# A two-layer diffusion block with routed experts: the expert stage written out by heads, sums one head behind, fourteen row slots, attention scores in two row tiles

## Chip, core and metric

One core of a Trainium2 chip. The metric is the device time of one execution in microseconds. The kernel before has a median of 5883.22 us over 3 runs (5875.23 to 5889.23).

## What is computed

All data is float32. 512 latent tokens and 256 context tokens of width 1024 pass through two layers; the result is the 512 latent tokens. A layer has a token mixer (a full attention of 8 heads, a banded attention of 8 heads with a window of 128, a short convolution, gates, an output projection, a layer norm) and then an expert stage, `peer`, which has most of the time. Cut to what matters:

```python
def peer(h, w_pq, sub_keys, u_tab, v_tab):        # blocks of 128 tokens
    def blk(xb):
        q = (xb @ w_pq).reshape(PEER_BLOCK, PEER_HEADS, 2, half)     # 8 heads, 2 x 128
        s = jnp.einsum('thpd,hpnd->thpn', q, sub_keys)               # 128 keys for each half
        s1, i1 = lax.top_k(s[:, :, 0], PEER_TOPK)                    # 16
        s2, i2 = lax.top_k(s[:, :, 1], PEER_TOPK)
        cand = s1[..., :, None] + s2[..., None, :]                   # 256 sums
        top, pos = lax.top_k(cand, PEER_TOPK)
        expert = jnp.take_along_axis(cand_idx, pos, axis=-1)         # of 16384 experts
        g = jax.nn.softmax(top, axis=-1)
        u = jnp.take(u_tab, expert, axis=0)                          # rows of 1024
        v = jnp.take(v_tab, expert, axis=0)
        a = jax.nn.gelu(jnp.einsum('td,thkd->thk', xb, u)) * g
        return jnp.einsum('thk,thkd->td', a, v)
```

For each token and head, 16 rows of 4 KB are gathered from `u_tab` and 16 from `v_tab`. Layer 0 has 6 tiles of 128 tokens in this stage and layer 1 has 4 (the context tokens are not needed there), so there are 48 + 32 = 80 heads of tiles, and for each one 32 gathers of 128 rows, 512 KB each: 16.78 MB for a head, 1342 MB in all.

## The kernel before

The program runs these stages in turn: modulation vectors, projection, attention, merge, output projection with a norm, expert stage; then the same for layer 1. The modulation vectors of layer 1 (12 blocks of weights, 2 MB each, loaded by SyncE's queue) are made during the last tile of the expert stage of layer 0.

**Expert stage.** `PH = 8` heads, `TOPK = 16` experts, `GR = 4` experts in a group, `GROUPS = 4`, `LAG = 2`. The loops over tiles and over pairs of heads are hardware loops (`Fori`), so most of a tile is one body that is run again. The engines work on head i like this:

- GpSimd (`head`, L459): waits for the indices of head i (`idx_done`), copies them to a small tile (L462), and issues for each group four gathers of u rows (L470), then four of v rows (L478). There are `UR = 4` slots for u rows and `VR = 8` for v rows. A u gather waits until the dot of the group before has read its slot (`dots_done`), a v gather until TensorE has used its slot two groups before (`v_used`). All gathers are in one instruction stream, so a gather that waits holds back all that stand behind it.
- VectorE (`head`, L1330): for each group four dots (L1347, one row of each token against `h_cur` in PSUM, result in `dots`), then the coefficients of the group (L1353, gelu times gate). Between the groups stands the routing of head i + 2, in three lumps: `highest_of_keys` after the second group (L1392 to L1402), `highest_of_sums` after the third (L1410 to L1421), `experts` after the fourth (L1427 to L1455). Each tile also has the norm of the tile before in its head 0, and the modulated input of the next tile (`next_h`) in its head 6.
- ScalarE (L937): gelu of a group (L945), four diagonal matrices from the coefficients (L952), and between them the copies of queries and scores for head i + 2 (L807) and an exp for its gates (L978).
- TensorE (`head`, L720): first the query of head i + 2 (8 products of 256 columns), its two transposes and the two products with the keys, each waiting for ScalarE's copy of the one before, and then for each of the 16 rows two products of 512 columns, diagonal times v row, added up in two PSUM banks (`sum_group`). A product in float32 shows as two weight loads and two matmul records, all with line L498.
- SyncE's queue loads three rows of 1024 values, broadcast to 128 partitions, for each tile (`next_rows`, `g2_row`).

**Attention** (`attend`, L570). For one head of one tile of 128 queries, the query tile `qz` has 128 rows of which 64 are zero (it is cleared once, and `spread_q`, L1128, writes the live half), and the keys lie in both halves of the partitions. Scores are one product over the whole depth of 128: 512 + 256 columns for full attention, 384 + 256 for banded attention, 256 for context tiles. Then come the maximum (L1151), exp (L874), six (or five, or two) transposes (L603), copies (L1165, L807) and the products with the values. TensorE does scores of head h, a part of the convolution, values of head h - 2, transposes of head h - 1, in this order. There are 4 latent tiles of 16 heads in each layer, 128 heads, and 2 context tiles of 16 heads in layer 0.

## Time and profile before

| | |
|---|---|
| median of 3 runs | 5883.22 us |
| the profiled execution | 5911.18 us |
| its span | 5909.1 us |
| mean granted TensorE clock | 0.895 |
| TensorE matmul busy | 4678.4 us (79%) |
| VectorE busy | 3070.9 us (52%) |
| GpSimd busy | 2452.8 us (42%) |
| bytes moved by DMA | 1516.42 MB, mean 257 GB/s |
| expert stage, layer 0, first gather to end of the norm | 1170.9 to 3562.0 us |
| expert stage, layer 1, first gather to end of the norm | 4352.1 to 5906.0 us |

The profile page gives the busy time of each engine over the whole span, so it mixes stages with different limits; the stages have to be read one by one. "PEclk" is the share of TensorE's full clock that was granted: 1.0 is 2.4 GHz, 0.5 is 1.2 GHz, and values between are mixtures of the two over the stretch. "DMA share" is the time that packets took on the core's 16 DMA engines, as a share of the stretch; as packets may overlap at their ends, it can pass 1.00 a little.

### The profile page before, as it was taken

How to read it: one execution, taken by the hardware profiler on the slowest of the kernel's cores; microseconds unless marked ns; L12 is line 12 of the kernel's file. 1: busy time of each engine (PE TensorE's matmuls, PEld its weight loads, DVE VectorE, ACT ScalarE, POOL GpSimd, SP SyncE). 2: the span in 40 equal slices, each digit the busy share in tenths (PEclk: the TensorE clock that was granted, in tenths of full speed). 3: DMA queues.
4: the chain of work that ended last, by engine and by line, in shares of the span. 5: the costliest groups of instructions: out<-in, count | busy, mean ns of one | idle time of the engine just before them, and what ended most of it. 6: DMA issues, size and time to landing. Idle time of an engine off the chain costs nothing.

```text
span 5909.1 us, 57460 instructions
## 1 busy us (share of the span) xinstructions
PE 4678.4 (79%) x14856; PEld 2445.9 (41%) x14856; DVE 3070.9 (52%) x7394; ACT 1155.1 (20%) x2903; POOL 2452.8 (42%) x2657
## 2 busy tenths in 40 slices
PE   5999899877776777777776768999967777777776
PEld 3477555433333333333333333664433333333332
DVE  2544210466656666666565545441165665665664
ACT  0222200122222222222121111231011222222221
POOL 0000000066656666666665550000036666666665
PEclk7999999888888898888888888999988888898888
DMA  6000012399989999999989990001459999999998
GB/s 264 4 18 21 16 53 81 118 358 356 359 321 355 355 354 359 339 365 361 335 339 351 404 380 30 18 25 59 161 215 343 346 354 356 366 362 339 346 355 323
DMA packets 394181, 1516.42 MB, mean 257 GB/s; under 512 B 44744, under 2 KB 45384, under 8 KB 389960
## 3 DMA queue, kind: packets, MB, share of 16 engines
q0 software_dynamic: 368640, 1342.34, 60.0%
q1 hardware_dynamic: 25416, 172.73, 7.7%
q8 instruction: 40, 0.66, 0.0%
q14 instruction: 85, 0.70, 0.0%
HBM read 1512.70 MB, written 2.20 MB: 256 GB/s over the span
## 4 chain that ended last, share of the span: by engine, by line
PE 44%; issue 20%; DVE 10%; DMA 9%; another core or an unknown queue 7%; POOL 6%; ACT 3%; POOLq 1%; SPq 0%; DVEq 0%; ACTq 0%
PE ps L498 42%; DMA arena<-in_u_tab,ist 7%; DVE arena L1347 5%; POOL arena L478 4%; POOL arena L470 2%; PE ps L603 1%; ACT arena L952 1%; ACT arena L807 1%; DMA arena<-in_v_tab,ist 1%; DMA arena<-in_w_mod 0%; PE ps L748 0%; DMA arena<-in_w_qkv 0%; POOLq L266 0%; DVE mx L1151 0%
## 5 line engine op out<-in xcount | busy, mean ns | idle before, releaser
L498 PE MATMUL ps<-arena 128*128 128x512 f32 (+4 forms) x11968 | 4393.8, 527 | 536.4 <-issue 292.7
L498 PEld LDWEIGHTS ps<-arena 128*128 128x128 f32 x11968 | 2243.0, 202 | 2650.3 <-issue 2321.8
L1347 DVE CUSTOM_DVE_ANT_0 arena<-arena,ps 128x1024 f32<-128x1024 f32 x1280 | 1545.6, 1221 | 945.4 <-DMA arena<-in_u_tab,ist 823.2
L478 POOL DMA_INDIRECT arena<-in_v_tab,ist x1280 | 1207.3, 943 | 899.5 <-PE ps L498 371.2
L470 POOL DMA_INDIRECT arena<-in_u_tab,ist x1280 | 1224.7, 957 | 559.2 <-issue 421.9
L462 POOL COPY ist<-arena 128x16 uint32 x80 | 17.2, 215 | 1973.7 <-DVE arena L1450 1973.4
L952 ACT ACTIVATE arena<-ident,coef 128x128 f32<-128x128 f32 x1280 | 408.8, 390 | 707.7 <-DVE coef L1353 397.3
L807 ACT COPY arena<-ps 128x256 f32<-128x256 f32 (+3 forms) x518 | 220.7, 432 | 1280.8 <-remote 518.1
L748 PE MATMUL ps<-ident,arena 128*128 128x128 f32 x160 | 48.8, 402 | 476.8 <-ACT arena L807 319.0
L945 ACT ACTIVATE gl<-dots 128x4 f32<-128x4 f32 x320 | 65.8, 206 | 1642.3 <-issue 1040.6
L748 PEld LDWEIGHTS ps<-ident,arena 128*128 128x128 f32 x160 | 21.0, 184 | 508.8 <-ACT arena L807 339.0
L1271 DVE TENSOR_TENSOR arena<-arena,ps 128x768 f32<-128x768 f32 (+1 forms) x32 | 26.3, 822 | 370.3 <-PE ps L498 370.3
L1165 DVE COPY arena<-ps 128x384 f32<-128x384 f32 (+1 forms) x128 | 79.9, 624 | 212.4 <-PE ps L603 211.8
L1392 DVE MAX8 v<-arena 128x8 f32<-128x128 f32 x160 | 38.9, 285 | 286.4 <-ACT arena L807 260.1
L874 ACT ACTIVATE arena<-ps,nm 128x768 f32<-128x768 f32 (+2 forms) x160 | 123.7, 773 | 314.6 <-DVE nm L1155 167.9
L1151 DVE TENSOR_REDUCE mx<-ps 128x1 f32<-128x768 f32 (+2 forms) x160 | 127.7, 798 | 79.0 <-PE ps L498 76.5
L498 PE MATMUL ps<-arena,csilu 128*2 128x128 f32 x1536 | 82.0, 343 | 95.9 <-DMA arena<-in_w_mod 54.4
L924 ACT ACTIVATE arena<-ps 128x768 f32<-128x768 f32 (+1 forms) x48 | 33.8, 704 | 571.9 <-PE ps L498 571.9
L603 PE MATMUL ps<-ident,arena 128*128 128x128 f32 x768 | 113.7, 278 | 5.4 <-ACT arena L874 5.4
L1267 DVE TENSOR_TENSOR arena<-arena,ps 128x768 f32 (+1 forms) x16 | 13.1, 820 | 191.5 <-PE ps L498 191.5
L945 ACT ACT_TABLE_LOAD x86 | 110.3, 1283 | 1.5
L1347 DVE DVE_READ_ACCUMULATOR2_ANT dots<- 128x1 f32 x1280 | 106.1, 83 | 0.0
(116 smaller groups left out, 1883.9 us busy)
## 6 DMA issues: line engine op xcount, KB each, us to landing
arena<-in_w_mod SPq DMA_DIRECT2D x24, 2048.0 KB
arena<-in_w_gb SPq DMA_DIRECT2D x48, 768.0 KB, 4.2
arena<-mods SPq DMA_DIRECT2D x42, 512.0 KB, 6.7
arena<-in_u_tab,ist POOLq DMA_INDIRECT x1280
arena<-in_v_tab,ist POOLq DMA_INDIRECT x1280
arena<-in_w_qkv SPq DMA_DIRECT2D x2, 6144.0 KB, 22.3
arena<-in_w_conv SPq DMA_DIRECT2D x24, 512.0 KB, 3.4
arena<-in_w_out SPq DMA_DIRECT2D x2, 4096.0 KB, 13.5
```

The costliest lines, as they stand in the source:

```text
L470: nc.gpsimd.indirect_dma_start(ur[:, k, :], None, u_rows, bass.IndirectOffsetOnAxis(ap=ist[b][:, q * GR + k:q * GR + k + 1], axis=0)).then ...
L478: nc.gpsimd.indirect_dma_start(vr[:, GR * (q % 2) + k, :], None, v_rows, bass.IndirectOffsetOnAxis(ap=ist[b][:, q * GR + k:q * GR + k + 1] ...
L498: return nc.tensor.matmul(o, lhsT, rhs, start=first, stop=last, skip_group_check=True)
L603: m = nc.tensor.transpose(bank(4 + j // 4, (j % 4) * P, (j % 4 + 1) * P), pr[h % 2][:, j * P:(j + 1) * P], ident[:])
L748: m = nc.tensor.transpose(bank(6, (2 + k) * P, (3 + k) * P), q_sb[:, k, :], ident[:])
L807: nc.scalar.copy(o, i).then_inc(s[name], 1)
L874: nc.scalar.activation(pr[h % 2][:, first * P:TOK], ps[:, o + first * P:o + TOK], ACT.Exp, bias=nm[:, h:h + 1], scale=SCALE, accum_out=sum ...
L945: nc.scalar.activation(gl[:, q % 2, :], dots[:, q % 2, :], ACT.Gelu).then_inc(s["gelu_done"], 1)
L952: nc.scalar.activation(dg[:, GR * (q % 2) + k, :], ident[:], ACT.Copy, scale=coef[:, q % 2, k:k + 1]).then_inc(s["diag_done"], 1)
L1151: ch.inc(v.reduce_max(mx[:, h:h + 1], ps[:, o + first * P:o + TOK], AX))
L1165: v.tensor_copy(pts[h % 2][:, first:4, :].rearrange("p a b -> p (a b)"), bank(4, first * P, BW)).then_inc(s["pta_done"], 1)
L1347: v.tensor_tensor_reduce(ur[:, k, :], ur[:, k, :], h_cur, 1.0, 0.0, ALU.mult, ALU.add, dots[:, q % 2, k:k + 1]).then_inc(s["dots_done"], 1)
```

## The change

- **GpSimd**: no copy of the indices. Gathers go row by row: u row k of head i, then v row k of head i - 1. `UR = 6`, so 14 slots in all; u gathers wait for the dot six rows before, v gathers for the sum eight rows before.
- **VectorE**: after every single dot stands one of 16 `route_step`s of head i + 2 (the same operations as before, cut in 16). The coefficients of all 16 rows of head i - 1 are one instruction, after the second dot of head i. The norm of the tile before is cut up over rows 3 to 7 of head 1 and 3 to 5 of head 2, the next input over rows 4 and 5 of head 3.
- **ScalarE**: one gelu for 16 rows, and 16 diagonals in one go.
- **TensorE**: query of head i + 3 (`LEAD = 3`), sums of head i - 1 rows 0 to 3, transposes, rows 4 to 7, products with the keys, rows 8 to 11, rows 12 to 15. The first product of a tile clears the banks itself; the product with `zeros` is gone.
- The loops of the expert stage are gone on all engines; everything is written out. The five rows for the tiles (`rows5`) are loaded once for each kind of token.
- **Attention**: `spread_q` writes the live query rows into both halves of `qz` (four copies in place of two, no clearing). Scores are two products of depth 64: the low half of the partitions with the first part of the keys, the high half with the rest, into two banks.

```diff
-UR, VR = 4, 8
-GR = 4
-GROUPS = TOPK // GR
+UR, VR = 6, 8
 LAG = 2
+LEAD = 3
...
-            def head(i, i_idx, b):
...
+            def gather_u(i, k):
+                row = TOPK * i + k
+                if k == 0:
+                    need(pool, "idx_done", i + 1)
+                if row >= UR:
+                    pool.wait_ge(s["dots_done"], row + 1 - UR)
...
+            def gather_v(i, k):
+                row = TOPK * i + k
+                if row >= VR:
+                    pool.wait_ge(s["v_used"], row + 1 - VR)
...
+                for i in range(heads + 1):
+                    for k in range(TOPK):
+                        if i < heads:
+                            gather_u(i0 + i, k)
+                        if i > 0:
+                            gather_v(i0 + i - 1, k)
...
-                    q = qz[branch][:, h, :]
-                    if branch == 0:
-                        if lat:
-                            mm(bank(o), q, kT[:, g, 0:BW])
-                        m = mm(bank(o + 1, 0, 2 * P), q, kT[:, g, BW:TOK])
+                    low, high = ((slice(64 * half, 64 * half + 64), qz[branch][64 * half:64 * half + 64, h, :]) for half in range(2))
+                    if branch == 0 and lat:
+                        mm(bank(o, P, BW), low[1], kT[low[0], g, 0:3 * P])
+                        m = mm(bank(o + 1, 0, 3 * P), high[1], kT[high[0], g, 3 * P:TOK])
+                    elif lat:
+                        mm(bank(o + 1, 0, 2 * P), high[1], kT[high[0], g, 6 * P:8 * P])
+                        m = mm(bank(o, P, BW), low[1], kT[low[0], g, ds(t * P, 3 * P)])
...
+                for i in range(heads + 1):
+                    t, h = divmod(i, PH)
+                    j = i + LEAD
+                    if j < heads:
+                        query(i0 + j, j % PH, n0 + j // PH)
+                    if i > 0:
+                        sums(i0 + i - 1, 0, 4)
+                    if j < heads:
+                        turn_query(i0 + j)
+                    if i > 0:
+                        sums(i0 + i - 1, 4, 8)
+                    if j < heads:
+                        key_scores(i0 + j, j % PH)
+                    if i > 0:
+                        sums(i0 + i - 1, 8, 12)
+                    if h == PH - 1 - LEAD and t + 1 < live[l]:
+                        turn_h(n0 + t + 1)
+                    if i > 0:
+                        sums(i0 + i - 1, 12, TOPK)
...
+                for i in range(heads + 1):
+                    t, h = divmod(i, PH)
+                    if i > 0:
+                        diagonals(i0 + i - 1)
+                    if i + LEAD < heads:
+                        copy_scores(i0 + i + LEAD)
...
+                    if i + LAG < heads:
+                        exp_top(i0 + i + LAG)
+                    if i < heads:
+                        gelu(i0 + i)
...
+                for i in range(heads):
+                    t, h = divmod(i, PH)
+                    if h == 0:
+                        tile_begins(n0 + t)
+                    for k in range(TOPK):
+                        dot(i0 + i, k)
+                        if k == 1 and i > 0:
+                            coefficients(i0 + i - 1)
+                        if i + LAG < heads:
+                            route_step(i0 + i + LAG, l, k)
+                        if h == 1 and t > 0:
+                            if k == 3:
+                                ends_read(l, t - 1)
+                            elif 5 <= k <= 7:
+                                norm_stats(tile_of(t - 1), fx, k - 5)
```

## Rows read from the trace of the kernel before

**Rows 1.** The page: bytes moved in 40 slices, and the queue of the gathers
```profile
GB/s 264 4 18 21 16 53 81 118 358 356 359 321 355 355 354 359 339 365 361 335 339 351 404 380 30 18 25 59 161 215 343 346 354 356 366 362 339 346 355 323
q0 software_dynamic: 368640, 1342.34, 60.0%
```

**Rows 2.** Busy time by stretch: PE, PEld, DVE, ACT, POOL, then clock, DMA share, GB/s
```profile
1170.00:3146.00 1976.00, 1470.26 (x3542) 707.27 (x3541) 1229.73 (x3106) 421.39 (x1117) 1246.43 (x1343) 0.87 0.93 349
4352.00:5884.00 1532.00, 1130.19 (x2726) 539.24 (x2725) 939.07 (x2360) 320.96 (x860) 978.73 (x1054) 0.87 0.93 352
```

**Rows 3.** Groups of GpSimd from 1170 to 3146 us
```profile
L470 POOL DMA_INDIRECT arena<-in_u_tab,ist x652 | 623.8, 957 | 259.2 <-issue 212.5 <-DVE dots L1347 28.0 <-POOL ist L462 11.9
L478 POOL DMA_INDIRECT arena<-in_v_tab,ist x651 | 614.7, 944 | 470.4 <-PE ps L498 189.8 <-issue 183.9 <-remote 75.1
```

**Rows 4.** Waits from 1170 to 3146 us: total, times, longest
```profile
DVE arena L1347 <- DMA arena<-in_u_tab,ist: 386.0, 209, 7.9
ACT arena L807 <- remote: 293.0, 41, 16.0
```

**Rows 5.** One lapse: the stretch 1630 to 1640 us, and the timeline before it
```profile
1630.00:1640.00 10.00, 10.00 (x22) 4.35 (x21) 8.42 (x29) 1.96 (x7) 3.21 (x4) 0.83 0.32 91
1623.89 0.94 POOL L470 DMA_INDIRECT arena<-in_u_tab,ist  x1 [0.30 <-issue]
1627.46 0.37 ACT L807 COPY arena<-ps 128x256 f32<-128x256 f32 x1 [16.00 <-remote]
1634.46 0.94 POOL L478 DMA_INDIRECT arena<-in_v_tab,ist  x1 [9.63 <-PE ps L498]
```

**Rows 6.** Full stretches: one of 20 us, and that of the 2 MB blocks
```profile
2260.00:2280.00 20.00, 19.58 (x46) 8.28 (x44) 15.12 (x44) 5.93 (x14) 13.37 (x15) 1.00 1.03 419
3222.00:3452.00 230.00, 174.21 (x1082) 84.97 (x1083) 123.79 (x336) 38.09 (x102) 119.42 (x130) 0.86 1.00 401
```

**Rows 7.** Timeline of the start: routing of one head, first gathers, first dots
```profile
1159.62 0.49 DVE L1392 MAX8 v<-arena 128x8 f32<-128x128 f32 x2 [11.91 <-ACT arena L807]
1169.57 0.23 DVE L1455 TENSOR_SCALAR arena<-te,tsum 128x16 f32<-128x16 f32 x1
1170.94 1.15 POOL L470 DMA_INDIRECT arena<-in_u_tab,ist  x1 [1.08 <-issue]
1181.65 1.22 DVE L1347 CUSTOM_DVE_ANT_0 arena<-arena,ps 128x1024 f32<-128x1024 f32 x1
1182.80 1.22 DVE L1347 CUSTOM_DVE_ANT_0 arena<-arena,ps 128x1024 f32<-128x1024 f32 x1
...
4352.07 0.96 POOL L470 DMA_INDIRECT arena<-in_u_tab,ist  x1 [0.91 <-POOL ist L462]
```

**Rows 8.** Timeline of the ends of both expert stages
```profile
3542.66 1.22 DVE L1347 CUSTOM_DVE_ANT_0 arena<-arena,ps 128x1024 f32<-128x1024 f32 x1
3544.90 8.81 PE L498 MATMUL ps<-arena 128*128 128x512 f32 x16 [5.89 <-ACT arena L952]
3560.80 1.23 DVE L1300 TENSOR_TENSOR x_all<-x_all,arena 128x1024 f32<-128x1024 f32 x1
...
5904.82 1.22 DVE L1300 TENSOR_TENSOR x_all<-x_all,arena 128x1024 f32<-128x1024 f32 x1
```

**Rows 9.** Timeline, weight loads of the sums at the two levels of the clock
```profile
2200.27 0.19 PEld L498 LDWEIGHTS ps<-arena 128*128 128x128 f32 x1 [0.24 <-issue]
2215.97 0.34 PEld L498 LDWEIGHTS ps<-arena 128*128 128x128 f32 x1 [0.52 <-issue]
```

**Rows 10.** Attention: a latent tile and a context tile by stretch, TensorE's timeline
```profile
435.00:520.00 85.00, 81.07 (x432) 59.67 (x432) 39.09 (x77) 23.90 (x55) 0.00 (x0) 1.00 0.06 19
607.00:640.00 33.00, 24.44 (x142) 17.02 (x142) 13.84 (x43) 14.92 (x51) 0.00 (x0) 0.96 0.00 1
443.52 4.46 PE L498 MATMUL ps<-arena 128*128 128x512 f32 x20
447.81 0.82 PE L603 MATMUL ps<-ident,arena 128*128 128x128 f32 x6
```

More of the change, by code:

```diff
@@ L766, in tile @@
-            def tile(n, last=False, mod=False):
-                for h in range(2):
-                    head(PH * n + h, h, h + LAG, n, True, True, n if h == 0 else None)
-                with pe.Fori(1, PH // 2 - 1) as r:
-                    for b in range(2):
-                        h = 2 * r + b
-                        head(PH * n + h, h, h + LAG, n, True, True, mod=(r - 1, b) if mod else None)
-                for h in range(PH - 2, PH):
-                    head(PH * n + h, h, h + LAG - PH, n + 1, True, not last, turns=not last and h == PH - 2)
@@ new lines, in sums @@
+            def sums(i, lo, hi):
+                n, h = divmod(i, PH)
+                for k in range(lo, hi):
+                    row = TOPK * i + k
+                    opens = h == 0 and k == 0
+                    if opens:
+                        need(pe, "f_read", n)
+                    pe.wait_ge(v_in[row % VR], 16 * (row // VR + 1))
+                    pe.wait_ge(s["diag_done"], row + 1)
+                    mm(bank(0), dg[:, k, :], vr[:, row % VR, 0:BW], opens, True)
+                    mm(bank(1), dg[:, k, :], vr[:, row % VR, BW:D], opens, True).then_inc(s["v_used"], 1)
@@ L783, in peer @@
             def peer(l):
                 n0 = n_tiles[l]
+                i0, heads = PH * n0, PH * live[l]
                 pe.wait_ge(s["wpq_in"], 16 * (l + 1))
                 pe.wait_ge(s["keys_in"], 16 * (l + 1))
-                for h in range(LAG):
-                    head(PH * n0 + h, h, h, n0, False, True, turns=h == 0)
-                with pe.Fori(0, live[l] - 1) as t:
-                    tile(n0 + t)
-                tile(n0 + live[l] - 1, True, l == 0)
+                turn_h(n0)
@@ L984, in tile, with diagonals @@
-            def tile(n, norm=None, last=False):
-                for h in range(2):
-                    head(PH * n + h, True, True, None, norm if h == 0 else None)
-                with act.Fori(1, PH // 2 - 1) as r:
-                    for b in range(2):
-                        head(PH * n + 2 * r + b, True, True)
-                for h in range(PH - 2, PH):
-                    head(PH * n + h, True, not last, n + 1 if not last and h == PH - 2 else None)
+            def diagonals(i):
+                act.wait_ge(s["coef_done"], i + 1)
+                for k in range(TOPK):
+                    if i > 0 and k in (0, TOPK // 2):
+                        act.wait_ge(s["v_used"], TOPK * (i - 1) + k + TOPK // 2)
+                    nc.scalar.activation(dg[:, k, :], ident[:], ACT.Copy, scale=coef[:, k:k + 1]
+                                         ).then_inc(s["diag_done"], 1)
@@ L995, in peer @@
                 norm0 = 2 * n0 + live[l]
-                for h in range(LAG):
-                    head(PH * n0 + h, False, True, n0 if h == 0 else None)
-                tile(n0)
-                with act.Fori(1, live[l] - 1) as t:
-                    tile(n0 + t, norm0 + t - 1)
-                tile(n0 + live[l] - 1, norm0 + live[l] - 2, True)
+                copy_hT(n0)
+                copy_scores(i0)
+                copy_scores(i0 + 1)
+                exp_top(i0)
+                copy_scores(i0 + 2)
@@ new lines, in _, with tile_begins, dot @@
+            h_cur = ps[:, 2 * BW:4 * BW]
+            def tile_begins(n):
+                need(dve, "hn_done", n + 1)
+                ch.inc(v.tensor_copy(h_cur, hn))
+                ch.wait()
+            def dot(i, k):
+                row = TOPK * i + k
+                u = ur[:, row % UR, :]
+                dve.wait_ge(u_in[row % UR], 16 * (row // UR + 1))
+                v.tensor_tensor_reduce(u, u, h_cur, 1.0, 0.0, ALU.mult, ALU.add,
+                                       dots[:, i % 2, k:k + 1]).then_inc(s["dots_done"], 1)
@@ L1459, in tile @@
-            def tile(n, t, l, norm=None, last=False, mod=False):
-                tile_begins()
-                for h in range(2):
-                    head(PH * n + h, h, h + LAG, True, True, l, *(((n, t), norm) if h == 0 else ()))
-                dve.sem_inc(s["v_turn"], 1)
-                with ch.loop(1, PH // 2 - 2, 2 * R_CHAIN) as r:
-                    for b in range(2):
-                        h = 2 * r + b
-                        head(PH * n + h, h, h + LAG, True, True, l, mod=(r - 1, b) if mod else None)
-                for h in range(PH - 2, PH):
-                    head(PH * n + h, h, h + LAG - PH, True, not last, l,
-                         turns=(n + 1, t + 1) if not last and h == PH - 2 else None)
```

622 lines of the change are left out of this document (270 added, 352 removed).

## The prediction

> **What bounds the kernel now.** I read the page first, for the stages. Its line of bytes moved shows two plateaus near 350 GB/s, slices 9 to 24 and 31 to 40, which are the two expert stages; the gathers' queue alone is 60% of sixteen DMA engines over the whole span [rows 1]. So two thirds of the time go to stages in which 1342 MB have to come in, and there the question is how full the DMA engines are. Next I read the busy times by stretch. From 1170 to 3146 us, before the weights of the next layer join in, the DMA share is 0.93 at 349 GB/s; in layer 1 it is 0.93 at 352 GB/s. TensorE is busy 74%, VectorE 62%, GpSimd 63% [rows 2]. DMA is the bound, and 7% of it lies idle. The first stretch holds 652 + 651 gathers [rows 3], 1303 / 32 = 40.7 heads, thus 1976 / 40.7 = **48.5 us for a head**; layer 1 has 1532 / 32 = **47.9 us**.
>
> Where do the 7% go? VectorE waits 386 us for u rows, GpSimd 190 us for TensorE before v gathers, and ScalarE 293 us, 41 times, for something that the profile calls remote [rows 3, 4]. One lapse shows how these hang together. ScalarE stands still for 16.00 us before a copy at 1627.46. The scores come late, TensorE can't start its sums, v slots stay taken, and GpSimd, which had issued at 1623.89, issues nothing until 1634.46; from 1630 to 1640 the DMA share is 0.32 [rows 5]. Everything stands in one order with little cover: u rows have four slots that come free and fill in one lump, and whatever delays sums or dots by more than some 6 us empties the queue. When it is full, share is 1.00 to 1.03 [rows 6].
>
> **The price of a full queue.** Both stretches give the rate at share 1.00: 349 / 0.93 = 375 and 352 / 0.93 = 378 GB/s. At 376 a head is 16.78 MB / 376 = **44.6 us**, 1.394 us a gather. Its ends: a stretch of 20 us had share 1.03 and 419 GB/s [rows 6]; 44.6 / 1.03 = 43.3 us is my low end, as the stretch of 20 us had few slow packets and its 40 us a head can't be kept up. If 4% stay idle, 46.5 us is the high end. I take 44.6, because over 230 us with a second source in the queues the share was 1.00 [rows 6], and the change gives a source of that kind: 14 slots, row by row.
>
> **Do the other engines fit into 44.6 us?**
> - GpSimd: 0.94 us plus 0.30 us before each gather [rows 5], 32 x 1.24 = 39.7 us, and the copy of the indices is gone. It fits, as the tightest. Moved past it: u row k now stands ahead of v row k of the head before, so a late sum also holds back u rows; the six u slots are 6 x 2.79 = 16.7 us of round trip, the eight v slots 22.3 us.
> - VectorE: dots follow each other by 1.145 us [rows 7], 16 are 18.3 us; the routing of one head runs from 1159.62 to 1169.80, 10.2 us [rows 7]. With the norm and the next input (about ten passes of 1.22 us for a tile, 1.5 us a head) this makes 30 us. In rows: 1.9 us against one u row in 2.79 us, and the worst row (dot, norm pass, routing step) some 4 us, which the slots cover.
> - TensorE: a weight load and the gap behind it give 0.43 us a record at the full clock and 0.86 us at half [rows 9]. Four records a row, 64 for a head: 27.5 us, and the query (16 records of half the width, 3.4 us), transposes and keys (1 us): 32 us. It fits at any granted share above 32 / 44.6 = 0.72; it has 0.87 now [rows 2].
> - ScalarE: busy 421 us of 1976 [rows 2]. It now does all 16 diagonals ahead of the copies of head i + 3. These are needed only a head later, so that is hidden; if the cover were gone, each head would wait about 16 x 0.3 = 5 us.
> - At the first rows of a tile the sums wait until the norm of the tile before has read the banks, now after row 3 of head 1. The v rows wait about 4 x 2.79 = 11 us, half of the round trip of 22.3 us; nothing is lost. If it were, 8 tiles x some 5 us = 40 us.
> - The loads of rows (three of 0.5 MB a tile, 1% of the bytes) mostly go: 0.4 us a head, kept as reserve.
>
> **The sum for the expert stages**, each from its first gather to the end of its norm.
> - Start. Only u rows flow during head 0. First gather to first dot is 1181.65 - 1170.94 = 10.7 us [rows 7]; then VectorE sets the pace, 18.3 + 10.2 us, and some 2 us for waits within steps: 41 us.
> - Steady: 47 and 31 heads of 44.6 us, 2096 and 1383 us.
> - Weights of layer 1: in the 230 us at share 1.00 GpSimd issued some 126 gathers, counted by its 130 busy instructions less 4 copies [rows 6]; 126 x 1.394 = 176 us, so 54 us belong to the 12 blocks.
> - End. The sums lie a head behind. After the last dot come 1.1 us to the first sum, 64 records x 0.43 = 27.5 us plus 1.9 us at the lower clock (8.81 us for 16 records instead of 6.9 [rows 8]), then the norm from 3553.7 to 3562.0, 8.3 us: 38.8 us. Before, it was 18.2 us, so this is a loss of 20.6 us in each layer.
>
> Layer 0: 41 + 2096 + 54 + 38.8 = 2230 us against 3562.0 - 1170.9 = 2391 us [rows 7, 8]: -161. Layer 1: 41 + 1383 + 38.8 = 1463 against 5906.0 - 4352.1 = 1554 us: -91. Together **-252 us**.
>
> **Attention.** A latent tile of layer 0 has TensorE busy 81 of 85 us at clock 1.00 [rows 10]: each microsecond of TensorE that goes is a microsecond of the tile. 20 records between two groups of transposes take 4.3 us, from 443.52 to 447.81 [rows 10]. By columns (0.43 us for 512) the scores are 4 records: 2 x 0.43 + 2 x 0.215 = 1.28 us (full) and 2 x 0.32 + 2 x 0.215 = 1.07 us (banded). After: 384 + 384, or 384 + 256. No row shows two products in different row halves of the array. If they run fully side by side, 0.64 us are left, saving 0.64 and 0.43, mean 0.53 us on 128 heads: -68 us. If nothing overlaps, the columns are as many as before: 0. If the array has to run empty at each change of its division, twice a head, I bound it by one weight load of 0.19 us [rows 9]: +0.38 x 128 = +49 us. I take the case between: records leave in order, and the two records of one product lie on the same rows, so only the second of the first product and the first of the second overlap. That leaves 3 x 0.32 = 0.96 and 0.215 + 0.64 = 0.86 us, saving 0.32 and 0.21, 0.27 x 128 = **-34 us**. Here the Trainium skill speaks against the change: its page TensorEngine Tiling (Array Packing), Key Properties, says that changing the tiling mode drains TensorE, and every head changes it twice. By that rule alone the term would be my upper end, +49. The two more copies a branch (0.42 us each) stand on VectorE, which is busy 39 of 85 us [rows 10]: nothing. The 32 context heads wait on a chain of engines, TensorE busy 24 of 33 us [rows 10]: nothing.
>
> Sum: -252 - 34 = -286 us. The profiled execution would go from 5911 to 5625 us. It lay 28 us above the median of the runs, so for the median I say 5883 - 286 = **5597 us**.
>
> **Rivals.**
> 1. *The rate has its own ceiling near 350 GB/s*, and the 7% are only how random rows look. I set it at 359 GB/s, where two of the full slices of layer 0 stand [rows 1]: 16.78 MB / 359 = 46.7 us a head, 78 heads x 2.1 = +164 us on my sum, 5761 us. Against it: 401 GB/s over 230 us and 419 over 20 us [rows 6]. The page DMA: Bandwidth & Descriptors of the Trainium skill, Where 436 GB/s comes from, has such a rule: for transfers between HBM and SBUF the HBM side binds at about 358 GB/s. The trace disagrees with it by its 401. Chance 0.06.
> 2. *The lapses stay*: the lockstep moves but a head keeps 48.5 and 47.9 us. Then only start and end count: 41 + 47 x 48.5 + 54 + 38.8 - 2391 = +22, 41 + 31 x 47.9 + 38.8 - 1554 = +11, with attention -34: 5882 us, no change. For it: ScalarE's remote waits have a cause that I don't see in a row. Against: sums are now a head late, so a wait of 16 us stays within the slots. Chance 0.04.
> 3. *Slower: TensorE becomes the bound at the half clock.* Sums would come one row in 2.79 us with a gap of about 1.1 us each, instead of bursts of 16 records. If the grant fell below 32 / 48.2 = 0.66, it would cost more than is won; at 0.50 a head is 64 us, 78 x 19.4 = +1513 us, 7110 us. For it: gaps everywhere. Against: the context tiles have such gaps, TensorE busy 74%, at clock 0.96 [rows 10], and a late TensorE has no gaps. Chance 0.06.
> 4. *The row tiles don't overlap*: 5631 us with the rest as forecast; inside my case.
>
> **The numbers.** My case has 0.84, the rivals 0.06, 0.04, 0.06. Its own ends: 43.3 us a head (-101) with full overlap (-34) is 5462; 46.5 us (+148) with drained arrays (+83) is 5828. Both ends at once are unlikely; 5480 to 5750 holds 8 in 10; rival 1 lies just above it and rival 2 outside. A measurement of this kernel can tell about 0.2%, 12 us, from no change. Faster by over 0.2%: 0.84 + 0.06 = 0.90 less 0.01 for bad ends, 0.89; within: 0.04; slower: 0.07.
>
> **What would show it.** Right: DMA share 0.99 or more and 370 to 380 GB/s in the expert stages; a head in 44 to 45.5 us; VectorE waiting for u rows at most rows; GpSimd at 0.9 of its time; no stretch of 10 us with share under 0.5 after head 0; 29 us of sums after the last dot; latent tiles of attention 4 us shorter. Wrong: TensorE's clock under 0.75; GpSimd waiting for TensorE in every head; score records that start one after the other; the share still at 0.93.

## The result and the profile after

The changed kernel takes **5760.18 us** (median of 10 runs, 5756.08 to 5766.30) against 5891.23 us of the kernel before (10 runs, 5860.00 to 5929.62): ratio 0.9779, 95% interval 0.9755 to 0.9804, faster by 131 us. The forecast was 5597 us, its range ended at 5750. The profiled execution took 5763.89 us, its span 5762.2 us, 146.9 us less than the span before. All times here and below are of undisturbed executions; a single one, of half_rows, took 8711 us and is left out.

Busy time by stretch, columns as in [rows 2]:
```profile
1170.00:3146.00 1976.00, 1520.61 (x3669) 678.94 (x3670) 1229.18 (x3148) 395.75 (x1034) 1291.29 (x1362) 0.93 0.94 364
4260.00:5720.00 1460.00, 1115.76 (x2646) 495.13 (x2646) 896.27 (x2269) 281.99 (x746) 956.91 (x1011) 0.92 0.94 364
5699.00:5719.00 20.00, 15.43 (x32) 5.23 (x31) 9.83 (x16) 0.00 (x0) 14.99 (x16) 1.00 1.02 415
606.00:672.00 66.00, 58.28 (x259) 42.72 (x259) 21.32 (x65) 24.78 (x79) 0.00 (x0) 0.50 0.00 0
```
The share of the DMA engines went from 0.93 to 0.94 and not to 1.00; TensorE's clock rose from 0.87 to 0.93. The third row is a stretch in which nothing disturbs: 16 gathers in 20 us, 415 GB/s, share 1.02. At that pace both GpSimd and the DMA engines are full, so this row alone can't say which of them sets it. The fourth is for later: three half tiles of context attention at clock 0.50, where the kernel before stood at 0.90 over as long a stretch (0.96 in the shorter one of [rows 10]).

The groups of GpSimd from 1230 to 3146 us, as in [rows 3]:
```profile
L459 POOL DMA_INDIRECT arena<-in_v_tab,idx x661 | 626.0, 947 | 461.6 <-issue 175.7 <-remote 118.4 <-PE ps L480 116.7
L449 POOL DMA_INDIRECT arena<-in_u_tab,idx x660 | 625.9, 948 | 202.9 <-issue 185.3 <-PE ps L480 10.4 <-DVE dots L1310 5.8
```
1321 gathers are 41.3 heads in 1916 us: **46.4 us a head** (before 48.5, forecast 44.6); layer 1, by its first and last issue, has 1478.7 / 32 = 46.2 us. The sum for the expert stages, first gather to end of the norm: layer 0 from 1170.9 to 3476.9, 2306 us (before 2391, forecast 2230); layer 1 from 4259.9 to 5759.1, 1499 us (before 1554, forecast 1463). So -85 and -55 us instead of -161 and -91; all that lies outside is -7 us instead of -34.

**Where the rest of a head goes.** The waits of the same stretch:
```profile
ACT arena L785 <- remote: 582.9, 45, 27.8
DVE arena L1310 <- DMA arena<-in_u_tab,idx: 488.3, 414, 7.9
POOL arena L459 <- remote: 118.4, 36, 5.7
POOL arena L459 <- PE ps L480: 116.7, 47, 8.0
```
ScalarE's remote waits, which I had seen in [rows 4] without a cause, did not go: 583 us instead of 293. GpSimd issues a gather every 1.245 us, but once in some 20 gathers the next comes only after about 5 us; all 66 such pauses stand before a v row. Against a steady pace of 1.245 us, the 1261 gathers that the kernel before issued between 1230 and 3146 us have 248 us of long pauses (72 over 1.5 us) and 98 us of small ones; the 1321 of the changed kernel have 243 us (66) and 25 us. Per head (39.4 and 41.3 of them) the small ones fell from 2.5 to 0.6 us, the long ones from 6.3 to 5.9. That is the gain: the copy of the indices and the small waits went, 1.9 us a head. The long pauses, which the forecast meant to win, are still there.

One of them, from the timeline (TensorE, ScalarE, GpSimd):
```profile
1526.05 5.44 PE L480 MATMUL ps<-arena 128*128 128x512 f32 x20 [0.52 <-DMA arena<-in_v_tab,idx]
1531.69 7.33 PE L480 MATMUL ps<-arena 128*128 128x512 f32 x16 [0.20 <-issue]
...
1531.14 4.78 ACT L921 ACTIVATE arena<-ident,coef 128x128 f32<-128x128 f32 x16 [4.87 <-issue]
1545.78 0.37 ACT L785 COPY arena<-ps 128x256 f32<-128x256 f32 x1 [9.86 <-remote]
...
1546.21 0.69 PE L715 MATMUL ps<-ident,arena 128*128 128x128 f32 x2 [7.20 <-ACT arena L785]
...
1541.02 0.94 POOL L449 DMA_INDIRECT arena<-in_u_tab,idx  x1 [0.30 <-issue]
1546.62 0.94 POOL L459 DMA_INDIRECT arena<-in_v_tab,idx  x1 [4.67 <-remote]
```
Read the second group against the first. ScalarE's copy of the queries at 1545.78 waits for one thing alone, the last product of the query, and that is the last of the 20 records that end at 1531.5: 14 us earlier. GpSimd's v row at 1546.62 waits for the first of the sums in the 16 records from 1531.69; its last record starts at 1533.05. TensorE had done its work, its semaphore increments had not arrived. (An increment is the step by which one engine's semaphore tells another that an instruction is done.) The trace records their arrival: those of the four sums, whose last records start at 1533.05, 1534.77, 1536.48 and 1538.42, come in at 1545.83, 1545.89, 1545.94 and 1546.00, in one burst. A burst can be found without the timeline (two or more increments of TensorE within 0.12 us), and the age of its oldest increment says how long they were **held**. Between 1230 and 3146 us: before 43 bursts, held 8.2 us in the mean; changed kernel 53 bursts, 13.0 us. Not every arrival is in the trace (604 of some 790 in this stretch), so each is paired with the latest product that fits, and a mean is good to about 1 us. In the attention stages, where GpSimd issues nothing, there is no burst. Bursts aside, 383 of the 604 arrivals are over 1 us late. About four fifths of the query's increments arrive in or just behind a pause of GpSimd, though only about a quarter of its products end then.

So there are two questions: is it really not the DMA rate that sets the head, and what do the held increments wait for?

### The profile page after: what moved, and what is told of

Same layout as the page of the kernel before. It is cut to its first block, busy times and chain, and to the rows that moved or that the text cites. A ratio compares the mean times of both kernels' runs of the same rounds, so it can differ in the third digit from the quotient of the medians.

```text
span 5762.2 us, 50012 instructions
## 1 busy us (share of the span) xinstructions
PE 4682.1 (81%) x14880; PEld 2318.0 (40%) x14880; DVE 2964.4 (51%) x7190; ACT 1070.6 (19%) x2651; POOL 2427.9 (42%) x2576
## 4 chain that ended last, share of the span: by engine, by line
PE 42%; issue 18%; DMA 11%; POOL 11%; another core or an unknown queue 8%; DVE 6%; ACT 3%; POOLq 0%; SPq 0%; DVEq 0%; ACTq 0%
PE ps L480 40%; POOL arena L459 6%; DMA arena<-in_u_tab,idx 5%; POOL arena L449 5%; DMA arena<-in_v_tab,idx 4%; DVE arena L1310 2%; ACT arena L921 2%; PE ps L587 2%; ACT arena L785 1%; DMA arena<-in_w_mod 0%; DMA arena<-in_w_qkv 0%; POOLq L447 0%; DVE arena L1132 0%; DVE mx L1118 0%
## 5 line engine op out<-in xcount | busy, mean ns | idle before, releaser
L480 PE MATMUL ps<-arena 128*128 128x512 f32 (+7 forms) x12032 | 4432.5, 528 | 750.6 <-issue 288.3
L480 PEld LDWEIGHTS ps<-arena 128*128 128x128 f32 (+1 forms) x12032 | 2119.3, 200 | 2979.5 <-issue 2101.5
L449 POOL DMA_INDIRECT arena<-in_u_tab,idx x1280 | 1215.0, 949 | 2388.8 <-DVE idx L1387 1982.6
L459 POOL DMA_INDIRECT arena<-in_v_tab,idx x1280 | 1209.4, 945 | 922.1 <-issue 353.1
L921 ACT ACTIVATE arena<-ident,coef 128x128 f32<-128x128 f32 x1280 | 384.5, 387 | 486.4 <-issue 217.9
L941 ACT ACTIVATE gl<-dots 128x16 f32<-128x16 f32 x80 | 17.3, 216 | 763.3 <-issue 635.0
L480 PEld LDWEIGHTS ps<-arena,csilu 128*2 128x2 f32 x1536 | 54.2, 106 | 160.2 <-issue 141.0
L587 PEld LDWEIGHTS ps<-ident,arena 128*128 128x128 f32 x768 | 95.7, 160 | 14.1 <-ACT arena L853 10.5
L1243 DVE TENSOR_TENSOR arena<-ps,arena 128x1024 f32<-128x1024 f32 x20 | 24.4, 1218 | 148.9 <-PE ps L480 144.9
```

Source lines behind the costliest of these rows:

```text
L449: nc.gpsimd.indirect_dma_start(ur[:, row % UR, :], None, u_rows, bass.IndirectOffsetOnAxis(ap=idx[:, at:at + 1], axis=0)).then_inc(u_in[ro ...
L459: nc.gpsimd.indirect_dma_start(vr[:, row % VR, :], None, v_rows, bass.IndirectOffsetOnAxis(ap=idx[:, at:at + 1], axis=0)).then_inc(v_in[ro ...
L480: return nc.tensor.matmul(o, lhsT, rhs, start=first, stop=last, skip_group_check=True)
L587: m = nc.tensor.transpose(bank(4 + j // 4, (j % 4) * P, (j % 4 + 1) * P), pr[h % 2][:, j * P:(j + 1) * P], ident[:])
L921: nc.scalar.activation(dg[:, k, :], ident[:], ACT.Copy, scale=coef[:, k:k + 1]).then_inc(s["diag_done"], 1)
```

## The experiments

All are edits of the changed kernel. They were measured in five sessions, in which the kernel before had medians from 5910 to 5981 us. Two kernels that differ from the changed one in nothing that matters gave 5760.7 and 5759.8 us, in the session in which the kernel before took 5910. I therefore compare times within the family, and give each ratio to the kernel before with its interval. That the changed kernel stays at 5760 us in the sessions with 5970 us (no_turn, every16_ctx, att_before, slots_8_6) and 5981 us (both) was not measured. One caution more: with the code of attention untouched, the latent tiles of layer 0 took 82.0 us in some kernels and up to 84.9 in others (three tiles 246.1 or 253.5 us). The tiles of 82.0 us have a granted clock of 1.00, those of 84.9 us one of 0.96. Why the same code got another clock is not shown. It moves the time by about 10 us, and I draw nothing from less.

**1. v slots that don't wait for TensorE** (v_free): 6171 us, 1.0419 (1.0379 to 1.0459).
```
-                    pool.wait_ge(s["v_used"], row + 1 - VR)
+                    pool.wait_ge(v_in[row % VR], 16 * (row // VR))
...
-                    mm(bank(0), dg[:, k, :], vr[:, row % VR, 0:BW], opens, True)
+                    mm(bank(0), dg[:, k, :], x_all[:, TILES - 1, 0:BW], opens, True)
```


> Left out: the sums read a resident tile instead of the v rows; the v rows are fetched all the same, and a v slot comes free when its own gather has landed. Theory A (GpSimd empties the queue each time it has to wait for TensorE's increments of the v slots): GpSimd no longer waits for TensorE, so a head falls from 46.3 towards GpSimd's own issue time, 32 x 1.245 = 39.8 us, at 415 GB/s or more; 78 heads x 5 to 6 us less, 5290 to 5400 us. Rival B (the rate has a ceiling of its own near 365 GB/s): the head stays at 46 us, about 5760 us. Theory A in the trace: the pauses of 4 to 5 us before v gathers are gone. If TensorE's increments are held up as long as GpSimd issues without a pause, then q copies of ScalarE come later than now (waits of over 16 us), and pauses appear before u rows instead, where a head's indices come late: about 5600 us.

The sums read a tile that is always there, in both products of a row, so that a v slot has no reader; the v rows still come. It was slower by 411 us, though GpSimd had one wait less. The waits of ScalarE and GpSimd's groups, 1230 to 3146 us:
```profile
ACT arena L785 <- remote: 801.5, 44, 36.3
ACT arena L785 <- issue: 271.0, 21, 34.9
```
```profile
L459 POOL DMA_INDIRECT arena<-in_v_tab,idx x593 | 570.1, 961 | 187.9 <-issue 180.6 <-DVE dots L1310 6.9 <-remote 0.3
L449 POOL DMA_INDIRECT arena<-in_u_tab,idx x592 | 564.0, 953 | 595.4 <-DVE dots L1310 348.8 <-issue 164.0 <-remote 82.7
```
The pauses before v rows are gone (187.9 us is the gap of 0.30 us, 593 times), as theory A said; but the increments are now held for 26.5 us in the mean, 38.5 at most, so copies, routing and coefficients come late and the pauses stand before u rows: 595 us idle, of which the gap is 178 us. The last sentence of the expectation had the mechanism, but with 5600 us it expected a gain where 411 us were lost. GpSimd's freedom to run on is what does the harm.

**2. Half the bytes** (half_rows): 5747 us, 0.9723 (0.9685 to 0.9761).
```
-            u_rows = u_tab.rearrange("l e d -> (l e) d")
+            u_rows = u_tab.rearrange("l e (c d) -> (l e c) d", c=2)
-                    ur[:, row % UR, :], None, u_rows, ...
+                    ur[:, row % UR, 0:BW], None, u_rows, ...
```


> Left out: only 2 KB of each gathered row is fetched (rows of 512 floats of other addresses), dots go over these 512, both halves of a sum read the same 512. GpSimd issues as many gathers as before, the bytes are halved. If TensorE's increments are held up by the load on the DMA engines: they arrive at once, no pauses, a head takes GpSimd's 39.8 us, in all 5250 to 5300 us. If they are held up by GpSimd's issuing as such: pauses of 4 to 5 us every 20 to 28 gathers stay, a head takes about 45 us, in all 5650 to 5720 us.

```profile
1230.00:3146.00 1916.00, 1506.35 (x3621) 686.50 (x3624) 841.43 (x3011) 389.84 (x1013) 1270.29 (x1327) 0.90 0.62 185
L459 POOL DMA_INDIRECT arena<-in_v_tab,idx x664 | 633.6, 954 | 443.9 <-issue 185.2 <-remote 162.0 <-PE ps L480 48.0
```
The v rows are halved in the same way, and a dot reads only the 512 values that came, so VectorE has less to do as well (841 us busy of 1916). This is the decisive run. The DMA engines are busy 62% at 185 GB/s, the last packet of a gather ends 3.2 us after its issue instead of 5.6, and the kernel is as fast as with all the bytes: 1327 gathers in the stretch against 1321, 54 bursts held for 15.1 us, pauses as before. That is 27 us above the 5650 to 5720 us that I had expected for this case. From one gather to the next are 1.254 us in the median: with half the bytes the pace is the same, so it is GpSimd's own. DMA was not the bound, and its load is not what holds the increments. Nor is it the number of gathers in flight: 3.2 us at this pace are between two and three, where the changed kernel has four to five.

**3. Slots divided otherwise** (slots_4_10: 5782 us, 0.9775 (0.9745 to 0.9806); slots_8_6: 5811 us, a single execution).
```
-UR, VR = 6, 8
+UR, VR = 4, 10
```


> 4 u slots and 10 v slots instead of 6 and 8. Theory A with the hold lasting until GpSimd stops: GpSimd can run two v rows further before it stops, so TensorE's increments are held for 14.1 + 2 x 2.5 = 19 us, the number of pauses falls from one in about 24 gathers to one in about 28, and each costs as much as now: 0.5 to 1 us a head less, about 5700 us. If the hold has a length of its own (14 to 16 us): it is covered by ten v slots (25 us), pauses mostly go, a head takes 41 to 44 us, 5400 to 5600 us. Rival: four u slots are too few for the round trip, the u rows come late, and the time rises to 5800 us or more.

> 8 u slots and 6 v slots. Holds were 8.2 us in the kernel before, 13.0 with 8 v slots issued row by row, 16.8 with 10, and 26.5 where v slots came free by themselves. If a hold lasts until GpSimd runs out of v slots, six slots give 13.0 - 2 x 2.2 = 9 us and more frequent pauses, one in about 16 to 20 gathers: 47 to 48 us a head, 5800 to 5900 us. If u slots limit instead, holds stay at 13 us.

Held: 8.9 us with 6 v slots, 13.0 with 8, 16.8 with 10, 26.5 where they come free by themselves. The hold has no length of its own: it lasts until GpSimd runs out of slots and stops. Both were a little slower. With ten v slots the long pauses fell from 243 to 232 us, but the small waits rose from 25 to 45, as only four u slots are left. With six v slots GpSimd stops more often: 77 pauses, 268 us.

**4. Breaks in the issuing.** GpSimd clears four columns after every fourth or eighth gather (rest4: 5760.7 us, 0.9746 (0.9700 to 0.9792); rest8: 5759.8 us, 0.9736 (0.9689 to 0.9782)); a gather that waits for the landing of the one 4, 5 or 6 before it (window4: 6327 us, 1.0693 (1.0641 to 1.0745); window5: 5804 us, 0.9822 (0.9773 to 0.9872); window6: 5782 us, 0.9788 (0.9738 to 0.9837)); the same as window4, but for one gather in eight (every8: 5973 us, 1.0113 (1.0070 to 1.0156)).
```
+                        if k % 4 == 3:
+                            pool.wait_ge(s["rested"], rests[0])
+                            nc.gpsimd.memset(rest[:, 0:4], 0.0).then_inc(s["rested"], 1)
+                            rests[0] += 1
```
That is rest8, and this every8:
```
+                back = row - 2
+                if back >= 0 and k % 4 == 0:
+                    pool.wait_ge(u_in[back % UR], 16 * (back // UR + 1))
```


> One small memset of GpSimd after every fourth gather; a copy of that kind put 0.83 us between two gathers in the kernel before, so the issue pace becomes (4 x 1.245 + 0.83) / 4 = 1.45 us a gather, 46.5 us a head. Theory C (TensorE's increments wait for a break in GpSimd's issuing, and a short one is enough): they are held for some 5 us instead of 13 to 14, the pauses of 4 us before v gathers go, and the head takes 46.5 us: the time stays near 5760 us. If a short break is not enough: the pauses stay on top, 46.5 + 6 us a head, 6150 us or more.

> The same after every eighth gather: 1.35 us a gather, 43.2 us a head. Theory C: increments are held for at most 10 us, which eight v slots cover (20 us), so the pauses go: 78 heads x 3 us less, about 5520 to 5580 us. If a short break is not enough: pauses stay, 43.2 + 6 us a head, 5950 us.

> GpSimd issues a gather only when the gather four before it has landed. At the steady latency of 5.5 us from issue to last packet that gives 5.5 / 4 = 1.38 us a gather or a little more, 44 to 46 us a head, with GpSimd standing still for a moment before each gather. Theory C: the moments are enough, TensorE's increments are held for under 3 us, no pauses: 5650 to 5760 us. If only a stop of some 4 us releases them: holds of 14 us stay and the head takes 50 us, 6050 us.

> GpSimd issues a gather only when the gather five before it has landed. With a window of four nothing was held, but a gather took 1.64 us, 6.6 us for four. Theory C (TensorE's increments wait as long as GpSimd issues at its full pace of 1.245 us; where each issue has a moment of rest behind it they come at once): with five in flight a gather takes 6.6 / 5 = 1.32 us, a head 42.2 us, no holds: 78 heads x 4 us less than the changed kernel, about 5450 us; at 1.38 us a gather, 44 us a head, 5590 us. If the rest is too short for the increments to pass, the holds of 13 us come back, with their pauses: 5760 us or a little more.

> The same with a window of six. Six times 1.245 us is 7.5 us, over the 6.1 us from issue to landing, so GpSimd rests only where a landing is late: theory C says that the holds of 13 us and the pauses of 4 us stay, 5760 us. If any bound on the gathers in flight is enough, 5450 to 5600 us.

> Only one gather in eight waits for the landing of the gather four before it; at 6.1 us from issue to landing that is one stop of some 1.2 us in 10 us, so 1.39 us a gather, 44.6 us a head. If one short stop in ten us lets TensorE's increments pass, they are held for at most 10 us, the slots cover it, the pauses go: about 5620 us. If only a stop of about 4 us does: the holds stay, and the stops come on top: 5850 us.

The memsets made no break at all: GpSimd's timeline of the second shows them inside the gap.
```profile
1506.52 0.93 POOL L462 DMA_INDIRECT arena<-in_v_tab,idx  x1 [0.30 <-issue]
1507.44 0.12 POOL L476 MEMSET rest<- 128x4 f32 x1
1507.75 0.94 POOL L452 DMA_INDIRECT arena<-in_u_tab,idx  x1 [0.19 <-issue]
```
The next gather starts 1.23 us after the last as ever, so these two runs tell nothing of the theory (and serve as the repeats above). The waits for landings are real breaks:
```profile
L463 POOL DMA_INDIRECT arena<-in_v_tab,idx x584 | 555.1, 950 | 416.9 <-DMA arena<-in_u_tab,idx 341.9 <-issue 44.9 <-DVE dots L1314 28.3
L451 POOL DMA_INDIRECT arena<-in_u_tab,idx x584 | 547.2, 937 | 396.6 <-DMA arena<-in_v_tab,idx 347.4 <-PE ps L484 35.0 <-issue 11.7
```
And two gathers of every8, from its timeline:
```profile
1507.68 0.94 POOL L462 DMA_INDIRECT arena<-in_v_tab,idx  x1 [0.30 <-issue]
1510.76 0.94 POOL L452 DMA_INDIRECT arena<-in_u_tab,idx  x1 [2.14 <-issue]
```
The groups are those of window4: each gather has 0.7 us of idle time in the mean, 1.64 us a gather. In every8 the stops shown are 2.1 to 2.8 us long. In both there is **not one burst** in 1916 us, and ScalarE's list of waits has no remote entry at all; clocks 0.97 and 0.96. With five in flight 43 bursts were left (11.7 us), with six 52 (13.2 us). Nor is any increment late alone: of 646 and 533 recorded arrivals none comes over 1 us after its product. As window5 and window6 wait for landings too and have their bursts, it is the rest that does it and not the wait. A stop of some 2.5 us every 10 us is enough.

In every8 the increments don't wait for the next stop either: those of products in the middle of eight gathers at full pace arrive at once. So the hold must take time to set in. I sorted the arrivals by how long GpSimd had been issuing, since its last stop, when the product ended. A stop is where the next gather starts over 2.2 us after the last; products that end within one are left out:
```
late by over 1 us, of all    0 to 10 us    10 to 15 us    over 15 us
before                        24 of 229     41 of 64      166 of 174
changed                       40 of 197     40 of 71      263 of 269
half_rows                     24 of 162     75 of 93      288 of 293
every8                         0 of 437      0 of 1          -
no_turn                      158 of 274     72 of 101     221 of 226
```
In the changed kernel most increments still pass during the first 10 us, some eight gathers, and almost none behind 15 us. Stops 10 us apart stay below that; the one stop in sixteen gathers further down does not. It is no fixed time: in no_turn more than half are late within the first 10 us.

But each rest is paid from the same account: every8 has no holds and 331 us of stops against the 243 us of pauses that it removed. The expected 5450 to 5760 us were wrong because I had counted stops of 1.2 us in every8, a window of four as 1.38 us a gather and a window of five as a steady 1.32 us.

**5. GpSimd's own increments, and rare stops** (no_turn: 5740 us, 0.9613 (0.9555 to 0.9670); every16_ctx: 5798 us, 0.9715 (0.9671 to 0.9759)).
```
-                pool.sem_inc(s["pool_turn"], 1)
```


> GpSimd no longer increments its own semaphore (which nobody waits for) ahead of each gather. If the steady stream of GpSimd's own increments is what holds up TensorE's: the holds of 13 us and the pauses of 4 us go, a head takes 40 to 42 us, about 5400 us. If it is the gathers' issuing itself: holds and pauses stay; the gap of 0.30 us between gathers may get a little shorter, 5700 to 5760 us.

> One gather in sixteen waits for the landing of the gather four before it, and the context tiles score with one product over 128 rows as in the run before. With one stop in eight (2.1 to 2.8 us each) nothing was held and a head took 48.6 us. One in sixteen gives (16 x 1.245 + 2.5) / 16 = 1.40 us a gather, 44.9 us a head, if the holds, at most 20 us long, are just covered by eight v slots: 78 heads x 1.4 us less than the changed kernel plus 20 us of the context tiles, about 5630 us. If holds of 13 to 16 us still run into the pauses in between: no gain from the stops, 5740 to 5780 us.

The line went out of both gathers, that of u rows and that of v rows. Without GpSimd's own increments there are 72 bursts, held 12.3 us, and as many pauses stay (70, 226 us), and the heads take 47.0 and 46.1 us against 47.3 and 46.2 (first to last gather, blocks of weights included): 20 us less, half of it within the 10 us from which I draw nothing. They are not the cause. One stop in sixteen, with the context tiles of ctx_dup (below), left 48 bursts, held 10.5 us, on top of the stops: nothing won.

**6. Attention** (ctx_one: 5772 us, 0.9757 (0.9728 to 0.9787); ctx_dup: 5741 us, 0.9723 (0.9673 to 0.9773); att_before: 5793 us, 0.9711 (0.9653 to 0.9770)).
```
-                        mm(bank(o, 3 * P, BW), low[1], kT[low[0], g, ctx0:ctx0 + P])
-                        m = mm(bank(o + 1, 0, P), high[1], kT[high[0], g, ctx0 + P:ctx0 + 2 * P])
+                        m = mm(bank(o + 1, 0, 2 * P), low[1], kT[low[0], g, ctx0:ctx0 + 2 * P])
```
That is ctx_one; ctx_dup has instead, with the scale halved for these tiles (as queries and keys stand in both halves, the sum is doubled),
```
+                        m = mm(bank(o + 1, 0, 2 * P), qz[branch][:, h, :], kT[:, g, ctx0:ctx0 + 2 * P])
```


> The scores of the context tiles as one product of 64 rows and 256 columns instead of two of 128 columns in two row tiles; the latent tiles stay in two row tiles. If the change between row tiles with short products is what makes the context tiles slow (88 instead of 68 us, at clock 0.50): they go back to 68 us at clock 0.9 or more, 2 x 20 = 40 us less in layer 0, about 5720 us. If the duplicated queries (more copies of VectorE) are the cause: no change, 5760 us.

> The scores of the context tiles as one product over all 128 rows (queries and keys stand in both halves, so the sum is doubled and the scale halved), 256 columns, nothing else changed. With one product of 64 rows the context tiles took 99 us for four half tiles at clock 0.50, against 88 in the changed kernel and 68 before. If products of 64 rows are what the clock falls for: clock 0.9 or more, 68 us, so 20 us less than the changed kernel, 5740 us. If the clock falls whatever the rows: about 90 us or more, 5765 us.

> The attention of the kernel before in the changed kernel: one product over 128 rows with zeroed halves, all tiles. From the two profiles: the latent tiles of layer 0 lose 3 us each (12 us), those of layer 1 1.3 us (5 us), the context tiles win 20 us in all. So 5760 + 17 - 20 = 5757 us. The forecast's term of 34 us for the row tiles would give 5794 us.

66 us of the context tiles, of ctx_one and of ctx_dup:
```profile
597.00:663.00 66.00, 60.30 (x188) 38.12 (x187) 20.30 (x63) 21.90 (x70) 0.00 (x0) 0.50 0.00 0
```
```profile
588.00:654.00 66.00, 47.57 (x269) 32.89 (x267) 29.71 (x90) 29.52 (x100) 0.00 (x0) 0.92 0.00 0
```
From the first context half tile to the end of the last they take 69.1 us before, 88.1 in the changed kernel, 99.4 with one product of 64 rows, 69.3 with one over 128 rows. So it is not the change of row tile between the two products but the 64 rows: with them the granted clock of this stretch is 0.50, with 128 rows 0.92; ctx_one and ctx_dup differ in nothing else but the scale. ctx_one was 12 us slower than the changed kernel, where I had expected a gain of 40 if the change of row tile were the cause. The latent tiles, which use 64 rows too, have no such fall: 1.00 in layer 0 of the changed kernel, 0.93 to 0.95 in three of the four tiles of layer 1. att_before, which has the attention of the kernel before in all tiles, was 33 us slower than the changed kernel, not 3 us faster as I expected. Its first gather came 2 us earlier, 11 us more went between the two expert stages (8 of them in attention of layer 1), and 21 in the expert stages, where nothing was edited. What those 21 us are was not settled; this is one of the kernels of the session with 5970 us.

**7. The two repairs together** (both): **5727.91 us** (5721.67 to 5732.69), 0.9574 (0.9531 to 0.9618).

> The context tiles' product over 128 rows together with GpSimd's unused increments left out. The two act in different stages: 20 us in attention (context tiles 69 instead of 88 us) and about 20 us in the expert stages (a head in 47.0 and 46.1 us). So 5760 - 20 - 20 = 5720 us. If the gain of either was only another layout of the program (latent tiles of layer 0 came at 82.0 or 84.5 us in kernels with the same attention), 5725 to 5745 us.

32 us under the changed kernel and better than either alone (5741 and 5740 us), though in another session. 19 us are the context tiles (69.3 us); the rest, 11.5 us in the heads of layer 0 and 2.6 in layer 1, is near those 10 us.

By stage, from the issue times of the gathers (us; held: mean age of the oldest increment of a burst):
```
kernel        time    48 heads  32 heads  held  bursts
before        5891    2370.9    1532.9     8.2   43
changed       5760    2272.1    1478.7    13.0   53
half_rows     5747    2261.3    1473.7    15.1   54
v_free        6171    2474.6    1641.6    26.5   34
slots_4_10    5782    2278.7    1490.3    16.8   47
slots_8_6     5811    2314.2    1503.6     8.9   60
window4       6327    2618.9    1715.9     -      0
window5       5804    2301.9    1485.1    11.7   43
every8        5973    2395.0    1559.9     -      0
no_turn       5740    2257.4    1473.9    12.3   72
both          5728    2260.6    1476.1    12.6   76
```

## Why the prediction was wrong

- **The failed step: "DMA is the bound", and with it 44.6 us for a full queue.** I read 0.93 of a resource as the bound and divided by the missing 7%. The undisturbed stretch runs at GpSimd's pace, 2 x 1.245 = 2.49 us a row, 39.8 us a head, and half_rows shows that half the bytes leave the time as it is. A head is 39.8 us plus pauses: 46.4 - 39.8 = 6.6 us. The steady term missed by 47 x 1.8 + 31 x 1.6 = 134 us, which is most of the forecast's error of 163 us. Attention and the rest outside missed by 27. Another 24 us come from the 28 us that the sum took off for the median, as the profiled execution of the changed kernel lies only 4 us above its median. The start and the other terms of the stages gave 22 back.
- **GpSimd: "It fits, as the tightest"** was the right number, 39.7 us, read the wrong way: it was the pace.
- **"a wait of 16 us stays within the slots"** took the hold as a disturbance of given length. It grows with the slots: 8.2 us became 13.0, because a later stop of GpSimd means a later release. The slots cannot cover what they cause. Rival 2, which said that the lapses stay, was nearest in kind; its head of 48.5 us missed the small waits, which did go (1.9 us a head). It had only 0.04.
- **Rival 1** gave 5761 us, 1 us from the result, for a wrong reason: there is no ceiling near 359 GB/s. half_rows at 185 GB/s takes the same time, and the changed kernel moves 415 GB/s from 5699 to 5719 us. The 358 GB/s that the page DMA: Bandwidth & Descriptors of the Trainium skill, Where 436 GB/s comes from, gives for the HBM side did not bind here.
- **End and norm held:** last dot to last pass 5720.6 to 5759.1, 38.5 us against the forecast 38.8. The start was too high: 35.5 us from the first gather to the first dot of the second head, in both layers, against 41. The timeline of the end, TensorE then VectorE:
```profile
5728.08 22.97 PE L480 MATMUL ps<-arena 128*128 128x512 f32 x52 [0.24 <-DMA arena<-in_v_tab,idx]
...
5751.09 1.23 DVE L1243 TENSOR_TENSOR arena<-ps,arena 128x1024 f32<-128x1024 f32 x1 [29.98 <-PE ps L480]
```
- **Row tiles.** The forecast of partial overlap had the sign, and somewhat too much. 20 records between transposes took 4.3 us before and 24 take 3.96 now (441.97 to 445.93). A latent tile of layer 0, at clock 1.00 before and after, takes 82.0 instead of 85.0 us, 3.0 us where 16 x 0.27 = 4.3 were forecast. That the latent part of layer 0 ends 17 us earlier, just as 64 heads of 0.27 us say, is in part luck: the first tile of the kernel before stood at 0.96 and took 87.9 us. Layer 1 has -3.5 us from its first to its last half tile instead of -17. There the clock took the gain back. A tile of layer 1 in the kernel before, one in the changed kernel, and the same code in the kernel with both repairs:
```profile
3787.40:3862.90 75.50, 70.72 (x386) 50.58 (x385) 37.19 (x73) 23.69 (x53) 0.00 (x0) 1.00 0.06 21
3622.70:3699.00 76.30, 72.11 (x386) 46.64 (x384) 38.74 (x76) 23.56 (x53) 0.00 (x0) 0.93 0.07 21
3592.30:3664.70 72.40, 67.93 (x386) 43.49 (x386) 38.75 (x76) 23.56 (x53) 0.00 (x0) 1.00 0.08 23
```
  At 1.00 the gain is 3.0 us a tile here too; at 0.93 it is gone. The upper end of +49 us, with a drained array at each change, did not come. The term that failed outright is that of the 32 context heads, put at nothing: +19 us.
- **Rival 3** (the half clock in the expert stages) did not occur there, where the clock was 0.93; the half clock occurred in the context tiles, the very place that I had called up against it.

## What to carry to other kernels

Before dividing by the idle share of the busiest resource, multiply the issue time of the engine that feeds it by the count: if the undisturbed stretches run at exactly that pace, the feeder may be the bound. Where a wait ends late with its producer long done, ask what the signal waits for; more buffers can make it later. Halving the bytes of each transfer, at the same count, is a cheap run that settles which of the two binds. And before a difference of some us is put down to an edit, the granted clock of the stretch has to be compared.

## What the runs showed of the hardware

- When GpSimd has issued indirect gathers at its full pace of 1.245 us for some 10 to 15 us, TensorE's semaphore increments no longer arrive (263 of 269 late in the changed kernel). They come in a burst once it stops, 3 to 4.5 us after the start of its last gather (medians 3.1 us before, 4.4 us in the changed kernel), held 8.2 to 26.5 us in the mean, depending on when that is. VectorE's mostly arrive at once: the gelu starts within 0.1 us of the last dot in 66 of 80 heads. With 0.7 us of rest per gather, or some 2.5 us in eight gathers, none is held (0 of 646 and 0 of 533). What holds them inside the chip was not found; it is neither the load of the DMA engines (62% in half_rows, held 15.1 us) nor GpSimd's own increments (no_turn, 12.3 us).
- A short GpSimd memset (0.12 us) between two gathers costs nothing, it fits into the gap of 0.30 us; the copy of 16 columns in the kernel before cost 0.83 us.
- Products of 64 rows in the context tiles brought the granted clock to 0.50; the same scores over 128 rows left it at 0.92. The latent tiles, with 64 rows too, got 0.93 to 1.00, and the same code another value in another kernel.
